# Residual rows kept from rows already on the chip, and one more buffer place, in a hybrid attention and convolution block

**Profiler page.** One profiled execution on the slowest core, in us unless ns is written; L12 is line 12 of the kernel. 1 busy time (PEld: TensorE's weight loads), 2 busy tenths in 40 slices (PEclk: granted clock), 3 DMA queues, 4 the chain that ended last, 5 costly groups with the idle time before them and its releaser, 6 DMA issues.

```text
span 675.2 us, 7335 instructions; the slowest of 8 cores (667.2 to 675.2 us)
## 1 busy us (share of the span) xinstructions
PE 534.4 (79%) x2614; PEld 246.9 (37%) x2614; DVE 158.6 (23%) x269; ACT 123.5 (18%) x196; POOL 22.3 (3%) x31
## 2 busy tenths in 40 slices
PE   5999999899999999539999996666556665656656
PEld 4888873223348677313333332111112111112111
DVE  3655559647521100203111111001001000000000
ACT  5543312333213121202211111001001000000000
POOL 0100002301020000000000000000000000000000
PEclk9999999799999999779999999999999999999999
DMA  8999969998999999997999999999999999998997
GB/s 256 331 310 334 338 231 320 342 338 265 285 330 339 334 335 340 338 315 240 341 340 333 337 336 339 338 342 339 338 330 339 338 340 332 325 326 298 310 338 235
DMA packets 30964, 216.30 MB, mean 320 GB/s; under 512 B 3472, under 2 KB 3600, under 8 KB 5136
## 3 DMA queue, kind: packets, MB, share of 16 engines
q1 hardware_dynamic: 30704, 215.23, 95.8%
q10 hardware_dynamic: 224, 0.59, 0.4%
HBM read 215.29 MB, written 0.52 MB: 320 GB/s over the span
## 4 chain that ended last, share of the span: by engine, by line
PE 47%; DMA 42%; SPq 5%; DVE 2%; issue 2%; ACT 1%; DVEq 0%; ACTq 0%
DMA w_raw<-in_w_down 21%; PE bank L1232 19%; PE bank L1104 13%; DMA w_raw<-in_w_gate 13%; DMA w_raw<-in_w_up 6%; SPq L506 5%; PE bank L1309 2%; PE bank L1258 2%; PE bank L1324 2%; PE bank L1310 2%; PE bank L1311 2%; DMA resid<-in_x_own 2%; DMA w_raw<-in_k_first 1%; PE bank L1146 1%; PE bank L1168 1%
## 5 line engine op out<-in xcount | busy, mean ns | idle before, releaser
L1232 PE MATMUL bank<-w_raw,fn 128*64 128x512 f32 x704 | 161.6, 597 | 48.3 <-DMA w_raw<-in_w_up 24.9
L1232 PE MATMUL bank<-w_raw,hid 128*64 128x512 f32 x344 | 83.3, 601 | 52.4 <-DMA w_raw<-in_w_down 52.4
L1232 PEld LDWEIGHTS bank<-w_raw,fn 128*64 128x64 f32 x704 | 50.6, 136 | 150.6 <-issue 150.3
L625 ACT ACTIVATE bottom<-bank 64x512 f32<-64x512 f32 x37 | 22.0, 593 | 301.3 <-PE bank L1232 287.5
L1232 PEld LDWEIGHTS bank<-w_raw,hid 128*64 128x64 f32 x344 | 24.7, 136 | 110.3 <-issue 110.3
L1232 PE MATMUL bank<-w_raw,own 128*64 128x512 f32 x256 | 64.8, 633 | 0.0
L1104 PE MATMUL bank<-wh,xh 128*128 128x512 f32 x128 | 50.4, 405 | 7.9 <-ACT wh L599 7.9
L1104 PE MATMUL bank<-w_lo,xh 128*128 128x512 f32 x128 | 48.7, 390 | 0.0
L1104 PE MATMUL bank<-wh,w_lo 128*128 128x512 f32 x128 | 48.7, 389 | 0.0
L1030 DVE TENSOR_TENSOR resid<-bank,resid 64x512 f32<-64x512 f32 x7 | 4.8, 682 | 126.8 <-PE bank L1232 109.0
L1232 PE MATMUL bank<-w_raw,mix 128*64 128x512 f32 x128 | 33.3, 668 | 1.1 <-DVE mix L1055 1.1
(11 more groups left out here) (145 smaller groups left out, 394.7 us busy)
## 6 DMA issues: line engine op xcount, KB each, us to landing
w_raw<-in_w_gate SPq DMA_DIRECT2D x44, 1024.0 KB, 19.7
w_raw<-in_w_up SPq DMA_DIRECT2D x44, 1024.0 KB, 20.9
w_raw<-in_w_down SPq DMA_DIRECT2D x43, 1024.0 KB, 12.8
w_raw<-in_w_in SPq DMA_DIRECT2D x32, 1024.0 KB, 19.4
w_raw<-in_w_out SPq DMA_DIRECT2D x16, 1024.0 KB, 18.4
w_raw<-in_w_v SPq DMA_DIRECT2D x8, 1024.0 KB, 16.9
w_raw<-in_w_k SPq DMA_DIRECT2D x7, 1024.0 KB, 25.5
w_raw<-in_x_rows SPq DMA_DIRECT2D x4, 1024.0 KB, 11.1
```

Of the source, the lines that this page charges most:

```text
L625: act.activation(bottom[:, n % 2, :], bank[OWN:P, BANK[b], :], ACT.Copy).then_inc(s_bottom, 1)
L1232: ins = pe.matmul(bank[rows, BANK[b], :], operand[:, skip + k, 0:OWN], w[:, kk * NB:(kk + 1) * NB], start=first and k < 2, stop=last and k ...
```

**Old kernel.**

| what | before |
|---|---|
| time, median of 2 runs | 676.08 us (675.38 to 676.77) |
| profiled execution, its own time | 676.81 us |
| its span, slowest core (core 5) | 675.2 us |
| spans of the 8 cores | 667.2 to 675.2 us |
| TensorE busy | 534.4 us (79%) |
| VectorE / ScalarE busy | 158.6 us (23%) / 123.5 us (18%) |
| moved by DMA | 216.30 MB, mean 320 GB/s |
| chain that ended last | TensorE 47%, DMA 42%, SyncE's queue 5% |

**Computes.**

```python
h_res = x                                            # (1, 512, 2048) float32
xn = rms_norm(h_res, attn_norm_w)
proj = xn @ w_in                                     # q, k, v, gate_b, gate_c, hc
...
attn = diff_attention(rope(rms_norm(q)), rope(rms_norm(k)), v, lam)
attn = rms_norm(attn, subln_w, 1e-5) * (1 - lam_init)
conv = gate_b * causal_depthwise_conv(gate_c * hc, conv_w)
h_res = h_res + concat([attn, conv]) @ w_out         # blocks O
fn = rms_norm(h_res, ffn_norm_w)
h_res = h_res + (silu(fn @ w_gate) * (fn @ w_up)) @ w_down   # blocks G, U, D
```

**Change tried.** In the x sums, the rows of x arrive as four units of 512 columns, with the core's own 64 tokens in partitions 0 to 63. ScalarE now copies these own rows out of each x unit into `resid`, which lies in partitions 64 to 127 of the region `cv`. The load of `x_own` is gone. VectorE adds both halves of an O or D block from PSUM directly into `resid`, so blocks O and D need no `copy_bottom`. The place (`cv`, 1) now serves units up to the end.

```diff
+COPIED = [b for b in BLOCKS if b[0] not in "OD"]
+COPY_NTH = {b: n for n, b in enumerate(COPIED)}
...
-PLACES += [("cv", 0, 0, UNIT_OF["Q1.0"]), ("cv", 1, 0, UNIT_OF["O1.0"])]
+PLACES += [("cv", 0, 0, UNIT_OF["Q1.0"]), ("cv", 1, 0, UNITS)]
...
-    resid = at("resid", cv + 8 * K, [OWN, D])
+    resid = at("resid", cv, [P, D])[OWN:P, :]
...
             def copy_bottom(b):
-                n = NTH[b]
+                n = COPY_NTH[b]
                 act.wait_ge(s_used, DONE[last_of(b)])
                 if n >= 2:
-                    act.wait_ge(s_evac, n - 1)
+                    act.wait_ge(s_evac, NTH[COPIED[n - 2]] + 1)
...
                 raw = w_raw[place(f"X{m}")][:, :].rearrange("p (t d) -> p t d", t=ST)[:, :, d]
+                if p % 2 == 0:
+                    act.activation(resid[:, m * NB:(m + 1) * NB], w_raw[place(f"X{m}")][0:OWN, 0:NB],
+                                   ACT.Copy).then_inc(s_xown, 1)
                 act.activation(rows_hi[p % 2][:, :, :], raw, ACT.Copy).then_inc(s_rhi, 1)
...
             for b in range(DB):
-                copy_bottom(f"O{b}")
-                if b == 0:
-
-                    act.dma_start(resid[:, :], x_own).then_inc(s_resid, 16)
                 resid_square(b)
...
-            for b in range(DB - 1):
-                copy_bottom(f"D{b}")
-
-            act.wait_ge(s_odd, 1)
-            act.wait_ge(s_evac, NTH[f"D{DB - 2}"])
-            act.activation(bottom[:, NTH[f"D{DB - 1}"] % 2, :], bank[OWN:P, BANK[f"D{DB - 1}"], :],
-                           ACT.Copy).then_inc(s_bottom, 1)
...
-                dve.tensor_tensor(part, bank[0:OWN, BANK[b], :], part, ALU.add).then_inc(s_res, 1)
+                dve.tensor_tensor(part, bank[OWN:P, BANK[b], :], part, ALU.add).then_inc(s_res, 1)
                 dve.wait_ge(s_res, step + 1)
-                dve.wait_ge(s_bottom, NTH[b] + 1)
-                dve.tensor_tensor(part, bottom[:, NTH[b] % 2, :], part, ALU.add).then_inc(s_evac, 1)
+                dve.tensor_tensor(part, bank[0:OWN, BANK[b], :], part, ALU.add).then_inc(s_evac, 1)
...
-            dve.wait_ge(s_resid, 16)
+            dve.wait_ge(s_xown, DB)
...
-            dve.wait_ge(s_bottom, NTH[b] + 1)
+            dve.wait_ge(s_odd, 1)
             dve.wait_ge(s_evac, NTH[b])
-            dve.tensor_tensor(part, bottom[:, NTH[b] % 2, :], part, ALU.add).then_inc(s_res, 1)
+            dve.tensor_tensor(part, bank[OWN:P, BANK[b], :], part, ALU.add).then_inc(s_res, 1)
...
                     ins = pe.transpose(bank[:, O_TURNS[b % 2], k * OWN:(k + 1) * OWN],
-                                       resid[:, b * NB + k * P:b * NB + (k + 1) * P], ident[0:OWN, 0:OWN])
+                                       resid[:, b * NB + k * P:b * NB + (k + 1) * P], ident[OWN:P, OWN:P])
```

More of the change, by code:

```diff
@@ L230, in halo_keep, with build @@
     return keep
-def build(nc, x_first, k_first, x_turned, x_rows, x_own, w_k, w_v, w_in, w_out, w_gate, w_up, w_down, pack_a, pack_b, mask_rows, out):
+def build(nc, x_first, k_first, x_turned, x_rows, w_k, w_v, w_in, w_out, w_gate, w_up, w_down, pack_a, pack_b, mask_rows, out):
     K = 1024
@@ L353, in build @@
     s_first = [sem(f"first_tiles_loaded{n}") for n in range(4)]
-    s_resid = sem("resid_loaded")
+    s_xown = sem("own_x_rows_kept")
     s_last = [sem(f"last_tiles_loaded{n}") for n in range(UK)]
@@ L839, in add_bottom @@
             def add_bottom(dst, b):
-                dve.wait_ge(s_bottom, NTH[b] + 1)
-                dve.tensor_tensor(dst, bank[0:OWN, BANK[b], :], bottom[:, NTH[b] % 2, :], ALU.add).then_inc(s_evac, 1)
+                dve.wait_ge(s_bottom, COPY_NTH[b] + 1)
+                dve.tensor_tensor(dst, bank[0:OWN, BANK[b], :], bottom[:, COPY_NTH[b] % 2, :], ALU.add).then_inc(s_evac, 1)
             def peak_of(p, e):
@@ L1445 @@
                      "x_turned": np.ascontiguousarray(turned), "x_rows": np.ascontiguousarray(by_rows),
-                     "x_own": np.ascontiguousarray(mine[:OWN]), **shared, "pack_a": np.ascontiguousarray(pack_a),
+                     **shared, "pack_a": np.ascontiguousarray(pack_a),
                      "pack_b": np.ascontiguousarray(pack_b), "mask_rows": np.tile(key_mask(order, core)[None, :], (P, 1))})
```

**Effect.** About level: a run takes 0.39% less time than it did.

| what | before | after |
|---|---|---|
| median of all executions | 676.40 us (42) | 672.64 us (44) |
| lowest | 673.39 us | 669.53 us |
| profiled execution, its own time | 676.81 us | 676.85 us |
| its span, slowest core | 675.2 us (core 5) | 675.2 us (core 3) |
| span of core 5 in it | 675.2 us | 670.8 us |

The ratio of after to before is 0.9961, with a 95% interval of 0.9943 to 0.9979: the kernel became 0.4% faster, about 2.6 us, where 5.6 us were forecast (676.1 to 670.5 us); the time of 672.6 us lies inside the stated range. The ratio leaves out executions far above the fastest of their own kernel, and for the kernel before these are 11 of 42, nine of them at 687.7 to 690.1 us, while nearly all of the changed kernel's stay in (42 of the 45 whose cores are listed), up to 679.2 us. The 31 of the kernel before that stay in lie between 673.4 and 678.0 us, with a median of 675.6 us.

A forecast was written before the change was run, and what follows sets the result against it. The second half was taken as bound by weight transfers, with full DMA engines and TensorE waiting. From 676.1 us, 4.1 us for the hole and 1.6 us for the bytes came off, giving 670.4 us; predicted 670.5 us, range 667.0 to 674.5 us.

The forecast's parts named there:

- The hole closes, and the rest of the wait stays hidden: After the first O block, 300 to 310 us: 4.1 us of DMA time come back; the rest of VectorE's 10.39 us is not gained.
- All cores and executions are like the profiled one: Whole kernel: unstated assumption; the sum from one profiled execution, 676.1 to 670.4 us, was given as the kernel's time.
- The gain does not depend on the clock: Whole kernel: unstated assumption; gains of 4.1 and 1.6 us were given with no term for the TensorE clock.
- The extra place as slack: Around the first O block: the extra place adds slack for one more unit; no separate time was given.
- 1.6 us for the 0.52 MB no longer read: Removed load of the residual rows: 0.52 MB fewer bytes at 337 GB/s save 1.6 us.
- The four copies cost nothing: In the x sums: four new ScalarE copies of about 0.6 us each; TensorE may lose one, which the slack absorbs.
- Nothing at the end: Behind the last matmul: next to nothing gained, since the ScalarE copy removed there was already hidden.

**Why the prediction was right in its mechanism and too large in its size.**

The main cause of the gain is that the first addition to the residual on VectorE no longer waits 10.4 us, just after the first O block, for the load of the residual rows. Where that wait stood, the DMA share was 0.68 from 300 to 305 us and 0.50 from 305 to 310 us; after the change it is 1.02 and 1.01 on the same core. With the load put back after the first O block and all else kept, four cores near full clock had a median span of 665.1 us, against 661.0 us with the whole change and 666.5 us before (12 cores each); with only the extra place taken back 16 such cores had 660.2 us. What brought the measured gain down to 2.6 us is the TensorE clock: in 18 of the 42 counted executions of the changed kernel it was lower on a pair of cores, and these took 5.3 us longer than the rest.

- **The hole closes, and the rest of the wait stays hidden: held near full clock.** The prediction counted 4.1 us from the DMA shares and not the 10.4 us of the wait, since afterwards the transfers set the pace. In the 24 executions in which all cores had a clock of 0.96 or more, the changed kernel took 670.9 us, against a forecast of 670.5 us and 675.6 us for the 31 counted executions of the kernel before: a gain of 4.7 us.
- **All cores and executions are like the profiled one: this step failed.** The sum was made from the trace of one execution, in which all cores had a mean clock of 0.972 to 0.978, and was given as the time of the kernel. So the 4.1 us were priced on a core whose granted clock was 1.00 in the x sums, and every execution was taken to be like it. In 18 of the 42 counted executions of the changed kernel one or two pairs of neighbouring cores were granted less; these took 676.2 us, more than the kernel before, and the median of all came to 672.6 us. In the profiled one, cores 2 and 3 ran at 0.81 through the x sums, which ended 13.5 us later than on a core at full clock before, and a hole of 5.9 us of DMA time opened at 260 to 290 us, which no part of the change touches. The 2.6 us set this mixture against the 31 executions of the kernel before, none above 678.0 us. Eleven more of that kernel took 687.7 us or longer and are not counted; the clocks of its executions are on record for the profiled one alone, so that these eleven had such a pair fits the next point but is not shown. The mean of all executions, with nothing left out, fell from 680.3 to 674.6 us. That this is the forecast of 5.6 us is luck, for it mixes gains at either clock.
- **The gain does not depend on the clock: assumed without being said, and wrong.** A core of the kernel before with 0.81 in the x sums and a mean of 0.939 waited 11.2 us for the load and moved 6.3 MB from 300 to 330 us, where full rate moves 10.1 MB, which is 11.3 us; the core of the forecast lost 5.9 us in the same way of counting. On it the DMA share was near 0 from 314 to 322 us, as soon as the load had landed; on the core of the forecast it was below 0.3 only from 303 to 307 us, although TensorE had stood still as long. Less was under way when the wait began: from 270 to 340 us a load of a gate unit took a median of 9.6 us from issue to landing, against 14.4 us near full clock. That the slow x sums leave this smaller lead, as their own hole suggests, is argued. Cores at a mean of 0.93 to 0.95 gained 14.7 us from the change and cores near full clock 5.5 us, in the same runs. On two chips on which most cores had a low clock in every kernel, the whole kernel went from 704.2 to 690.9 us and from 705.3 to 691.4 us.
- **The extra place as slack: right only at a low clock.** It was said to add room for one more unit. Near full clock it is worth nothing that could be seen (660.2 us without it, 661.0 us with it, on few cores), for the hole does not form once the wait is gone: without the extra place such a core has a DMA share of 1.00 from 290 to 310 us. At 0.93 to 0.95 it is worth 3.1 us (671.8 against 668.7 us), about the time of one unit of 1.05 MB at 337 GB/s; whole kernels at a low clock differed by 3.6 us on one chip and 1.7 us on another.
- **1.6 us for the 0.52 MB no longer read: not shown.** With these bytes still read, but over 100 us before they are needed and with no copies, cores had the same spans as with the whole change (669.0 against 668.7 us at 0.93 to 0.95, and 688.0 us both at 0.89 to 0.91). So the term is at most 0.3 us there, unless the copies cost about as much as the bytes. Near full clock, for which the forecast was made, this was not measured: there the sum of 4.1 and 1.6 us stands against a measured 4.7 to 5.5 us, but not each of its terms.
- **The four copies cost nothing: held.** They took 0.63 us each, and the last matmuls of the x sums ended at 273.3 us before and after, on a core near full clock.
- **Nothing at the end: held.** The last matmuls take 2.55 us and the last addition 0.69 us after the change, 2.55 and 0.68 us before.

Long stretches with full DMA engines run at 335 to 341 GB/s in these traces. The Trainium skill, "SBUF — State Buffer", section "The DMA setup-cost knee", states some 330 to 340 GB/s for transfers of 1 MiB, the size of the units here, and the traces agree.

**What to carry to other kernels.**

A small load that is issued just before its use, on a core whose queue is full of weights, can take many times what its bytes are worth (10.4 us for 0.5 MB here); look whether its rows have already passed through the chip for another purpose, or free its region so that it can be issued early: at a low clock both gave the same gain to within 0.3 us. Price such a wait by what the DMA engines lose behind it, and price it twice, on a core near full clock and on one whose clock was low in the stage before it: here the loss was 5.9 and 11.3 us for the same load. Before a sum made from one trace is given as the time of a kernel on eight cores, look at the clocks of all cores in all executions, and at the stage in which they are low, for the slowest core sets the metric.

**What the hardware showed that was not expected.**

The TensorE clock was mostly lowered for pairs of neighbouring cores. In the profiled execution after the change, cores 2 and 3 had 0.81 of full speed in the x sums from 190 us on and again from 300 to 340 us, which is neither of the two levels of 1.2 and 2.4 GHz, while core 5 had 1.00 over the same x sums and cores 0 and 1, of the same die as cores 2 and 3, had means of 0.980 and 0.984. In two other executions all four cores of that die had means of 0.806 to 0.825; they took 703.0 and 705.0 us. Before the fall TensorE had been busy without a break since 10 us but for a few us near 125 and 185 us, on core 3 as on core 5. The Trainium skill, "TensorE: Matmul & The Clock Gate", section "Seeing it yourself", states a third level of 13/16 of full speed (81.2%), set by a peak-current limit that takes a whole die. The level agrees with the 0.81 of the rows; that the whole die is taken does not agree with this execution, where two cores of a die had it and the other two did not.

Sets of executions differ much in it: one set of the kernel before has a median of 676.4 us, and on the three chips of the experiments it took 704.2 to 705.3 us. Whether the chip makes the difference is not shown.

Where the low clock lies in the span matters more than its mean: of three cores with means of 0.943 to 0.945 in one execution, that with 0.81 from 50 to 150 us took 679.9 us, that with 0.81 in the x sums 671.7 us, and that with 0.81 only behind them 658.4 us.

In the profiled execution, core 5 of the changed kernel also has a short hole at 560 to 570 us, where the DMA share is 0.83 and the rate 292 GB/s, which the kernel before does not have there. What makes it was not tried.
